# RWKV pairs and feed-forward tail: pieces of a hand-written order moved, additions shared out anew

### What is the reference?

```python
# RWKV-7, 8 heads of 64, for each step t:
w_log = -softplus(-(w0 + tanh(wd) @ w_up)) - 0.5;  decay = exp(-exp(w_log))
a  = sigmoid(a0 + ad @ a_up)                      # "rate"
kk = kf * k_k;  kk = kk / max(sqrt(sum(kk * kk)), 1e-12)
kf = kf * (1 + (a - 1) * k_a)
sa = S @ -kk
S  = S * w + sa (kk * a)^T + v kf^T;   o = S @ r
bonus = sum(r * kf * r_k) * v
# feed-forward
u = h2 @ w_up;  z = conv(u, width 3) + b;  za, zb = split(z)
ff = (silu(za) * zb) @ w_down
y  = x1 + g2 * rmsnorm(ff)
```

### Which lines change?

In `order` the pieces of a block are rearranged. `turn 1` and `solve` come directly behind `turn 0`, ahead of chain 4. `decay` comes ahead of chain 5. `p2b` of both halves comes ahead of `rate`. `spread` comes ahead of `norm` and `scan`. `root`, `rkk`, `kk` and `bonus` come later, `kk` and `bonus` behind J3, and `exps` behind Q. `norm` is cut in two: the matmuls stay `norm`, ACT's subtraction and Ln become `floor`, behind X. `exps` is cut in two: R's exponential becomes `expr`, ahead of `root`; POOL's `whole_decay`, and DVE's `alpha`, now wait for it alone.

In the tail, the third gating goes behind the eight additions of the first third and its low part behind the next addition. Thirteen of the 24 additions of X1 go from DVE to POOL (`sums_on_pool`), with the scaled chunk written to `acc` in place of PSUM. `NORMS_AFTER` sets behind which addition each scaling stands. `tail_total` and `tail_root` come behind k = 1 in place of k = 3. ACT takes a logarithm of one column at k = 4 of each third. The squares have other places (`TAIL_ROOM`), and SP waits for POOL's count where POOL adds.

The diff, cut to its core; of the two lists a part is shown:

```diff
-        PREP = ("decay", "rate", "norm", "root", "kf", "rkk", "kk", "bonus", "scan", "exps", "alpha", "kappa", "beta",
+        PREP = ("decay", "rate", "norm", "floor", "root", "kf", "rkk", "kk", "bonus", "scan", "expr", "exps", "alpha", "kappa", "beta",
...
-                      ("p2a", 3), ("chain", 9), ("mnk", 1), ("rate", 0), ("p2b", 0), ("chain", 10), ("p2b", 1), ("scan", 0),
+                      ("chain", 8), ("mnk", 1), ("p2b", 0), ("chain", 9), ("p2b", 1), ("rate", 0), ("chain", 10), ("W1", 0),
+                      ("W1", 1), ("chain", 11), ("spread", 0), ("norm", 0), ("scan", 0), ("chain", 12), ("X", 0), ("X", 1),
...
+        NORMS_AFTER = {(1, 3): [(0, 0)], (1, 4): [(0, 1)], (1, 5): [(0, 2)], (1, 6): [(0, 3)], (1, 7): [(0, 4)], (2, 0): [(0, 5)],
+                       (2, 1): [(0, 6)], (2, 2): [(0, 7)], (2, 3): [(1, 0)], (2, 4): [(1, 1)], (2, 5): [(1, 2)],
+                       (2, 7): [(1, k) for k in range(3, KD)] + [(2, k) for k in range(KD)]}
+        def sums_on_pool(t, k):
+            return k < 5 if t == 2 else k % 2 == 1
...
@@ sync
-                sp.wait_ge(s("y_ready"), n + 1)
+                if sums_on_pool(t, k):
+                    sp.wait_ge(s("y_summed"), sums_before(t, k, True) + 1)
+                else:
+                    sp.wait_ge(s("y_ready"), sums_before(t, k, False) + 1)
@@ tensor
-                if t >= 1 and k == 3:
+                if t >= 1 and k == 1:
                     tail_total(t - 1)
@@ scalar
-                elif piece == "norm":
+                elif piece == "floor":
                     act.wait_ge(*nth("p_norm", j + 1))
...
+                elif piece == "expr":
+                    act.wait_ge(*nth("scan", j + 1))
+                    if j >= 2:
+                        act.wait_ge(s("outer_mm"), 2 * j - 2)
+                    nc.scalar.activation(R[par].rearrange("p u c -> p (u c)"), F0[:, 0:T], ACT.Exp, scale=-KAPPA
+                                         ).then_inc(signal("exp_r"), 1)
                 elif piece == "exps":
                     act.wait_ge(*nth("scan", j + 1))
                     act.wait_ge(*nth("p_bonus", j + 1))
-                    if j >= 2:
-                        act.wait_ge(s("outer_mm"), 2 * j - 2)
-                    nc.scalar.activation(R[par].rearrange("p u c -> p (u c)"), F0[:, 0:T], ACT.Exp, scale=-KAPPA)
...
                 nc.scalar.activation(tail_square(n), acc[:, k, THIRDS[t]], ACT.Square).then_inc(s("sq_c"), 1)
-                if t >= 1 and k == 3:
+                if n == KD - 1:
+                    tail_hi(2)
+                if k == 4:
+                    nc.scalar.activation(eps[:, 4 + t % 2:5 + t % 2], eps[:, 0:1], ACT.Ln)
+                if t >= 1 and k == 1:
                     tail_root(t - 1)
@@ gpsimd
-                pool.wait_ge(*nth("exps", j + 1))
+                pool.wait_ge(*nth("exp_r", j + 1))
...
+            def tail_y(t, k):
+                w = min(SL, T - t * SL)
+                y = acc[:, k, t * SL:t * SL + w]
+                pool.wait_ge(s("y_scaled"), sums_before(t, k, True) + 1)
+                nc.gpsimd.tensor_tensor(y, y, x1_of(t)[:, k, 0:w], ALU.add).then_inc(s("y_summed"), 1)
             for t, k in TAIL:
                 if k < KD - 1:
                     tail_sum(t, k)
+                for x in NORMS_AFTER.get((t, k), ()):
+                    if sums_on_pool(*x) and x[0] == 0:
+                        tail_y(*x)
+            for t, k in TAIL[KD:]:
+                if sums_on_pool(t, k):
+                    tail_y(t, k)
@@ vector
-                    dve.wait_ge(*nth("exps", j + 1))
+                    dve.wait_ge(*nth("exp_r", j + 1))
...
+                if sums_on_pool(t, k):
+                    nc.vector.scalar_tensor_tensor(y, y, gate[:, 1, k, 0:1], ps[:, 6 + t % 2, 0:w], ALU.mult, ALU.mult
+                                                   ).then_inc(s("y_scaled"), 1)
...
+            for t, k in TAIL:
+                tail_add(t, k)
+                if (t, k) == (0, KD - 1):
+                    tail_gate(2)
+                elif (t, k) == (1, 0):
+                    tail_low(2)
+                for x in NORMS_AFTER.get((t, k), ()):
+                    tail_norm(*x)
```

More of the change, by code:

```diff
@@ L266, in order @@
             if j < 0:
[L267 to L268 removed]
+                return [("decay", 0), ("sample", 0), ("rate", 0), ("sample", 1), ("norm", 0), ("floor", 0), ("root", 0), ("sample", 2), ("kf", 0),
+                        ("rkk", 0), ("sample", 3), ("kk", 0), ("bonus", 0), ("sample", 4), ("scan", 0), ("expr", 0), ("exps", 0),
                         ("alpha", 0), ("kappa", 0), ("beta", 0), ("ends", 0)]
             pieces = [("p1a", 0), ("p1a", 1), ("chain", 0), ("p1a", 2), ("low", 0), ("chain", 1), ("p1a", 3), ("chain", 2),
[L271 to L275 removed]
[4 rows of a table removed]
+                      ("nbt", 0), ("values", 0), ("chain", 3), ("low", 1), ("values", 1), ("turn", 0), ("turn", 1),
+                      ("solve", 0), ("chain", 4), ("p1b", 0), ("p0", 0), ("nbt", 1), ("decay", 0), ("chain", 5), ("p1b", 1),
+                      ("p0", 1), ("chain", 6), ("p2a", 0), ("p2a", 1), ("chain", 7), ("mnk", 0), ("p2a", 2), ("p2a", 3),
+                      ("chain", 8), ("mnk", 1), ("p2b", 0), ("chain", 9), ("p2b", 1), ("rate", 0), ("chain", 10), ("W1", 0),
+                      ("W1", 1), ("chain", 11), ("spread", 0), ("norm", 0), ("scan", 0), ("chain", 12), ("X", 0), ("X", 1),
+                      ("kf", 0), ("chain", 13), ("floor", 0), ("J1", 0), ("chain", 14), ("J1", 1), ("chain", 15), ("rkk", 0),
[4 rows of a table added]
             of_chain = ("chain", "outer")
@@ L290, in order @@
                     if x[0] in PREP:
-                        if x[0] not in ("decay", "rate", "scan", "bonus", "norm", "root"):
+                        if x[0] not in ("decay", "rate", "scan", "bonus", "norm", "floor", "root", "expr"):
                             out.append(("update", n))
@@ L313, in build_program @@
             "prep_mm": {"decay": ["p_decay"], "rate": ["p_rate"], "norm": ["p_norm"], "bonus": ["p_bonus"]},
-            "prep_act": {"decay": ["sig_decay"], "rate": ["sig_rate", "k_square", "k_rate"], "norm": ["k_floor", "k_log"], "root": ["k_norm"],
+            "prep_act": {"decay": ["sig_decay"], "rate": ["sig_rate", "k_square", "k_rate"], "floor": ["k_floor", "k_log"], "root": ["k_norm"], "expr": ["exp_r"],
                          "exps": ["exps"]},
@@ L1342, in _, with tail_hi @@
             act.wait_ge(s("g_done"), FC)
+            def tail_hi(t):
+                act.wait_ge(s("g_third"), t + 1)
+                nc.scalar.activation(act2[:, 1, 0, THIRDS[t]], G[:, THIRDS[t]], ACT.Copy).then_inc(s("hi_third"), 1)
             for t in range(3):
@@ L1413, in _ @@
                         small_copies(j + 1)
-                    elif piece == "exps":
+                    elif piece == "expr":
                         whole_decay(j + 1)
@@ L1981, in _, with tail_gate @@
             z, u = Z[:, 1], U[:, 1]
-            for t in range(3):
+            def tail_gate(t):
                 dve.wait_ge(s("third_out"), t + 1)
@@ L1999, in _ @@
                                         ALU.subtract).then_inc(s("lo_third"), 1)
+            for t in range(2):
+                tail_gate(t)
+                tail_low(t)
             def tail_add(t, k):
```

46 lines of the change are left out of this document (17 added, 29 removed), and 8 rows, old and new, of the table pieces.

### Where does the old version spend its time?

One profiled execution on the slowest core, in us unless ns is written; L12 is line 12 of the kernel. 1 busy time (PEld: TensorE's weight loads), 2 busy tenths in 40 slices (PEclk: granted clock), 3 DMA queues, 4 the chain that ended last, 5 costly groups with the idle time before them and its releaser, 6 DMA issues.

```text
span 1659.0 us, 28738 instructions
## 1 busy us (share of the span) xinstructions
PE 1431.8 (86%) x12458; PEld 1332.1 (80%) x12458; DVE 834.9 (50%) x1052; ACT 544.1 (33%) x715; POOL 115.0 (7%) x183
## 2 busy tenths in 40 slices
PE   4799998777477786779749999999999999999994
PEld 1799998444366675469728999999999999999994
DVE  3743333663655567361186545545445454454557
ACT  3311211555355531332244231322323223132234
POOL 0000000000212220112121000000000000000013
PEclk7899999898699997689979999999999999999997
DMA  8341111441000010112122111111111111111122
GB/s 343 109 115 52 39 51 40 165 168 65 1 3 3 3 37 24 57 39 115 38 115 83 50 53 49 42 46 38 63 38 51 38 38 63 38 51 39 42 86 103
DMA packets 36280, 107.60 MB, mean 65 GB/s; under 512 B 5640, under 2 KB 14616, under 8 KB 35280
## 3 DMA queue, kind: packets, MB, share of 16 engines
q1 hardware_dynamic: 36192, 106.30, 18.5%
HBM read 93.29 MB, written 11.40 MB: 63 GB/s over the span
## 4 chain that ended last, share of the span: by engine, by line
PE 72%; DVE 16%; ACT 6%; issue 3%; DMA 2%; SPq 1%; DVEq 0%; ACTq 0%
PE ps L513 48%; PE ps L918 11%; PE ps L667 4%; DMA raw<-ada 2%; DVE Z L1916 2%; PE ps L645 2%; PE ps L560 1%; DVE S L1571 1%; PE ps L589 1%; DVE mx L1573 1%; DVE acc L1950 1%; PE ps L494 1%; DVE ps L2027 1%; PE ps L768 1%; DVE acc L2028 1%
## 5 line engine op out<-in xcount | busy, mean ns | idle before, releaser
L513 PE MATMUL ps<-XS,spl 128*128 128x344 f32 x5112 | 813.1, 321 | 38.1 <-DVE XS L1879 20.6
L513 PEld LDWEIGHTS ps<-XS,spl 128*128 128x128 f32 x5112 | 808.7, 189 | 41.4 <-issue 25.2
L918 PE MATMUL ps<-act,spl 128*128 128x344 f32 x1440 | 230.8, 320 | 0.8
L918 PEld LDWEIGHTS ps<-act,spl 128*128 128x128 f32 x1440 | 226.9, 188 | 3.3 <-DVE acc L1950 3.3
L1916 DVE SCALAR_TENSOR_TENSOR Z<-U,par,Z 128x1023 f32<-128x1023 f32 x86 | 110.3, 1283 | 154.9 <-ACT Z L1298 149.4
L1280 ACT ACTIVATE spl<-raw 128x1024 fp32r<-128x1024 f32 x66 | 68.4, 1054 | 284.1 <-PE ps L918 198.4
L1950 DVE TENSOR_TENSOR acc<-acc,ps 128x1032 f32<-128x1032 f32 x80 | 98.4, 1230 | 112.0 <-PE ps L918 111.9
L1504 DVE TENSOR_TENSOR spl<-raw,spl 128x1024 fp32r<-128x1024 f32 x28 | 34.2, 1225 | 170.8 <-ACT spl L1018 170.8
L1869 DVE TENSOR_TENSOR spl<-raw,spl 128x1024 fp32r<-128x1024 f32 x66 | 79.6, 1222 | 61.3 <-ACT spl L1280 60.1
L1018 ACT ACTIVATE spl<-raw 128x1024 fp32r<-128x1024 f32 x28 | 29.6, 1060 | 211.0 <-PE ps L513 211.0
L1295 ACT ACTIVATE U<-ps 128x1032 f32<-128x1032 f32 x43 | 44.3, 1029 | 152.0 <-PE ps L513 150.3
(11 more groups left out here) (301 smaller groups left out, 1610.6 us busy)
## 6 DMA issues: line engine op xcount, KB each, us to landing
raw<-ada SPq DMA_DIRECT2D x48, 512.0 KB, 5.1
raw<-up SPq DMA_DIRECT2D x44, 512.0 KB, 3.5
raw<-down SPq DMA_DIRECT2D x22, 512.0 KB, 3.8
raw<-w_in SPq DMA_DIRECT2D x20, 512.0 KB, 3.6
xT<-xT SPq DMA_DIRECT2D x4, 1032.0 KB, 11.8
X<-xT SPq DMA_DIRECT2D x1, 4128.0 KB, 12.9
x_dram<-X SPq DMA_DIRECT2D x8, 516.0 KB, 2.6
o_y<-acc SPq DMA_DIRECT2D x24, 172.0 KB, 1.8
```

Of the source, the lines that this page charges most:

```text
L513: mm = nc.tensor.matmul(ps[:, 3 * bank_set + t, 0:SL], w[:, a, k * P:(k + 1) * P], x[:, k, b, t * SL:(t + 1) * SL], start=(k == order[0] a ...
L918: mm = nc.tensor.matmul(ps[:, 3 * (y % 2) + t, 0:SL], w[:, a, k * P:(k + 1) * P], act2[:, f, b, t * SL:(t + 1) * SL], start=(f == 0 and n ...
```

### What were the times without the change?

| what | value |
|---|---|
| time, median of 3 runs | 1670.96 us (1659.0 to 1673.98) |
| the profiled execution | 1661.17 us; its span 1659.0 us |
| busy share of the span | PE 86%, PEld 80%, DVE 50%, ACT 33%, POOL 7% |
| chain that ended last | PE 72%, DVE 16%, ACT 6%, issue 3%, DMA 2% |
| stage: block 0 (no chain) | 439.5 to 492.1 us |
| stage: blocks 1 and 2 | 492.1 to 547.0 and 547.0 to 602.0 us |
| stage: block 3 and the last chain | 602.0 to 657.2 and to 679.5 us |
| stage: feed-forward loop | 887 to 1594 us, PE busy 706.2 of 707.0 |
| stage: tail | 1594 to 1659 us, PE busy 41.9, DVE 46.8, ACT 30.0, POOL 18.1 |

### What happened to the run time?

The changed kernel takes 1624.5 us in the median of four runs (1623.0 to 1627.1), the kernel before 1670.5 in the four beside it (1659.0 to 1674.0). The spans of the profiled executions, 1659.0 and 1625.3 us, differ by 33.7 us. The medians differ by 46.

The account below looks back on a forecast made before the run. Order-made waits, no engine full, were taken to bound the RWKV pairs, and TensorE the unchanged feed-forward loop. Pairs 28.5 + tail 8.8 = 37.3 us off 1661.2 gave 1623.9, or 1633.7 at the median's level; forecast 1629, range 1616 to 1649.

Parts of the forecast that it names:

- steps 1 and 2: Pair: turn 1 before chain 4 ends POOL's solve at T 17.4, us from first `p1a`; decay fills a 1.49-us wait.
- step 3: Pair: p2b ahead of rate lets W1 start at T 16.9, not 20.7 (3.8 us), and run 1.2 us shorter.
- steps 4 and 5: Pair: spread starts at T 19.45, X at 22.7 instead of 31.3 (8.6 us); scan and kf then follow spread.
- 44.0: Block 0, the one without a chain before it: from 52.6 us to this length, 8.6 us saved.
- the block's 3.1: Last block, with sample updates in place of preparation: AR's additions at T 49.8 instead of 52.9, 3.1 us saved.
- steps 6 and 7: Block's end: Q at T 36.5, not 45.4; VectorE's late work puts the next `p1a` at 47.1, not 55.0: 7.9 us.
- The lock: Rival: VectorE and POOL still exclude each other, now at kk or the gating; 1639 to 1645 us, chance 0.27 with late chain.
- 8 + 2 to 8 us: Lock rival's cost: 8 us at kk and the gating if exponentials don't hide it, another 2 to 8 in late chain copies.
- R's exponential counted at nothing: Block's end: separating it from exps shortens alpha by 1.6 us, but kappa waits for exps anyway, so no gain counted.
- Tail: After the feed-forward loop: later gating, thirteen additions on POOL, early Ln loads; end at 1648.0, 8.8 us earlier, bounds 4 to 11.5.
- The level: Whole kernel: the median of before lay 9.8 us above its profiled execution; the next could lie at either, 1623.9 or 1633.7.
- the likeliest case: Whole kernel: the change works as walked through and saves 30 to 42 us, chance 0.62.

Follow-up runs that it names:

- tail-only kernel: The changed tail with the RWKV pairs in the order of the kernel before: median 1662.2 us, ratio 0.994 to the kernel before.
- The undone run: The changed kernel with rate's matmuls put ahead of both halves of p2b again: median 1633.0 us.
- the pairs alone: The changed order of the RWKV pairs with the tail of the kernel before: median 1632.3 us, ratio 0.978 to the kernel before.

### Why was the prediction right, and where not?

1. *Turns, DW and decay* (steps 1 and 2): right. POOL's last solve operation takes 0.22, not 2.29, and the 1.49 us wait is gone. Two things were not seen. Chain 4's copy comes later, as the step says, but it is waited for in block 3 (2.05 us), where no decay fills the time. And there is what the wait of 1.49 cost. The prediction used the trace's 0.69 us behind 1.49 as evidence that the clock holds. The tail-only kernel has 1.13 behind the same 1.49, and 3.80 instead of 2.00 for decay.
2. *W1* (step 3, 3.8 + 1.2): right in place and length, T 16.8 and 2.03 us. The undone run gave 2.1, 2.8 and 1.5 in the three blocks, since W1 came at T 18.2, only 1.4 late, and behind its wait the clock fell in block 1 and not in block 2. The rest of the 3.8 is the work of the moves ahead of it: the step's 5.0 was where W1 would come, not what the block gains by this move alone.
3. *Spread and X* (steps 4 and 5): right to 0.1 us, T 19.3 and 22.7, in blocks 1 and 2. In block 0 the spread waits 3.54 us for POOL's solve, yet the block came out at 43.6 for 44.0. In block 3 X came at T 22.8 instead of 21.5, and 0.7 us of the block's 3.1 are missing. The walk was right for a full clock: with the pairs alone X came at T 21.3 and the block saved 3.6. In the changed kernel's trace the clock fell behind the wait for chain 4's copy.
4. *J1 to Q, kappa to ends* (steps 6 and 7): Q at T 36.0 for 36.5, the next `p1a` at 46.9 for 47.1. ScalarE's table load waited with R's exponential for the outer product, which the step did not see; the root came late for kk, by 0.82, and the slack before kappa hid it.
5. *The lock*: as the rival had it, it moved to kk (2.11 for 1.28) and the gating (2.26 for 1.17), and as the forecast had it, the exponentials hid it in the pairs. Of its 8 + 2 to 8 us nothing showed there; in the tail it is in the 0.8 of the next point but one.
6. *R's exponential counted at nothing*: wrong as a price. The walk had silently used it, since alpha ran under Q's copies; the run without it cost 12.3 us.
7. *Tail*, 8.8 predicted, 7.0 measured, 1.8 missing. First addition to 0.1 us; first scale 0.8 late, behind the gating that was lengthened beside POOL's sums (1.1); last root 1.1 late through POOL's last sum; the end of VectorE's last operation 0.8 late; and then 3.2 us from there to the end instead of 2.2, in stores behind POOL's additions, a term that the sum did not have. With the additions on VectorE it is 2.2.
8. *The level*. On the basis of the profiled execution 1623.9 was predicted and 1627.1 measured (both with what lies around the span): 1.7 of the 3.2 are the first stage, 1.8 the tail, and the rest nearly cancels. The prediction then went half way up to the median's level, 1633.7, to 1629. The step that failed is this one: it took the whole distance from before's trace to its median (9.8 us then, 9.4 in the runs beside the changed kernel) as a level at which the changed kernel could lie as well, and put half of it into the forecast. The changed kernel's median lies 2.6 below its trace. By what the tail-only trace shows, the distance was a clock that fell in waits, most of which the change removes. That the median (1624.5) meets the 1623.9 of the sum without this step is luck: the sum missed its own execution by 3.2, and the median happens to lie 2.6 under that. For a median execution of before the gain is 46 us, above the 30 to 42 of the likeliest case. That the clock is the cause of the distance rests on the tail-only trace and on time and clock going together over thirteen runs; no run held the clock by itself.
